# Products of two heads interleaved by row half, and six small moves in the order of a two-block transformer kernel

## The diff under test

- The level products of two heads, and the scores of window and near units, are issued alternately from the lower and the upper 64 rows instead of head by head. Memory units keep their order.
- The norm sum of two further phases (`up2_0_1_0` and `up2_1_1_0`, the first up product of the second feed-forward of each layer of the second stack) comes after the whole first slab product and not in its middle.
- ScalarE's split of one slab in window attention moves from unit 4 to unit 6, and its split 14 of the gated phase from after the near units to unit 6; VectorE's splits 12, 13 and 14 of that phase move as well, the last in two halves.
- In near attention TensorE weighs a unit before it turns the one before; VectorE's norm of a near unit is cut in two, with other work between at the end.
- In window units without a memory slab ScalarE copies the turned probabilities before the exponentials of the next unit.

```diff
--- before.py
+++ after.py
@@ -136,7 +136,7 @@
 NEAR_OUT = ((), (), (0,), (1,), (2,), (3,), (4,), (5,))
 ROPE_TILES = (8, 9, 0, 1, 2, 3, 4, 5, 6, 7)
 MEM_UNITS = (0, 3, 7, 8, 11, 12, 15, 16)
-MEM_SPLITS = {1: 2, 4: 3, 9: 4, 10: 5, 12: 6, 13: 7, 16: 8, 17: 9}
+MEM_SPLITS = {1: 2, 6: 3, 9: 4, 10: 5, 12: 6, 13: 7, 16: 8, 17: 9}
 OUT_FILL = {17: (0, 0, 4), 18: (0, 4, 8), 19: (1, 0, 4)}
 
 STEPS = [256, 128] + LEVELS
@@ -577,6 +577,14 @@
         cuts = [a] + [c for c in (BANK,) if a < c < b] + [b]
         return [(i // 2 * 2 + c // BANK, c % BANK, c - a, d - c) for c, d in zip(cuts, cuts[1:])]
 
+    def score_order(u):
+
+        pieces = [(i, piece) for i in range(u.nh) for piece in score_pieces(u, i)]
+        if u.kind == "memory":
+            return pieces
+        half = len(pieces) // 2
+        return [piece for pair in zip(pieces[:half], pieces[half:]) for piece in pair]
+
     def out_row(u):
         return o_all[:, u.j, :] if u.kind == "near" else tmp[:, u.f % 2, :]
 
@@ -887,7 +895,7 @@
                     first_out(q, 8, 12)
                 first = 1
             if rms is not None:
-                if p.norm == MID + 1:
+                if p.norm == MID + 1 or p.name in ("up2_0_1_0", "up2_1_1_0"):
                     slab(0, 0)
                     token_rms(rms)
                 else:
@@ -986,14 +994,13 @@
                 pe.wait_ge(s_read, u.n)
             if u.kind == "memory" and u.layer == 0:
                 pe.wait_ge(evac, EV0 + Q * (MEM_SLAB + 4))
-            for i in range(u.nh):
-                for bank, col, off, n in score_pieces(u, i):
-                    o, keys = ps[:, bank, col:col + n], u.k[i]
-                    if u.kind == "near":
-                        o = o.rearrange("p (r c) -> p r c", c=SLAB_C)
-                    else:
-                        keys = keys[:, off:off + n]
-                    last = pe.matmul(o, u.q[i], keys, start=True, stop=True)
+            for i, (bank, col, off, n) in score_order(u):
+                o, keys = ps[:, bank, col:col + n], u.k[i]
+                if u.kind == "near":
+                    o = o.rearrange("p (r c) -> p r c", c=SLAB_C)
+                else:
+                    keys = keys[:, off:off + n]
+                last = pe.matmul(o, u.q[i], keys, start=True, stop=True)
             last.then_inc(s_ready, 1)
 
         def turn_probs(u):
@@ -1091,17 +1098,18 @@
                             pe.wait_ge(vt_ready, NVT[f"gla{l}"] + 1)
                     elif 2 * j + half >= 3:
                         pe.wait_ge(a_read, places + 2 * j + half - 2)
-                    for hd in (2 * half, 2 * half + 1):
-                        lo, to = GLA_DK * (hd % 2), ps[:, level_bank(j, half) + hd % 2, :]
-                        if j == 0:
-                            for b in range(SB):
-                                last = pe.matmul(to[:, b * P:(b + 1) * P], gqk[lo:lo + GLA_DK, 2 + half, b * P:(b + 1) * P],
-                                                 gqk[lo:lo + GLA_DK, half, b * P:(b + 1) * P], start=True, stop=True)
-                            continue
-                        queries, keys = (dec[lo:lo + GLA_DK, s % 3, part, half, :] for part in range(2))
+                    heads = [(slice(GLA_DK * n, GLA_DK * (n + 1)), ps[:, level_bank(j, half) + n, :]) for n in range(2)]
+                    if j == 0:
+                        for b in range(SB):
+                            cols = slice(b * P, (b + 1) * P)
+                            for rows, to in heads:
+                                last = pe.matmul(to[:, cols], gqk[rows, 2 + half, cols], gqk[rows, half, cols],
+                                                 start=True, stop=True)
+                    else:
                         for c0, s0_, t0, w in level_products(STEPS[s], d):
-                            last = pe.matmul(to[:, c0:c0 + w], keys[:, s0_:s0_ + P],
-                                             queries[:, t0:t0 + w], start=True, stop=True)
+                            for rows, to in heads:
+                                last = pe.matmul(to[:, c0:c0 + w], dec[rows, s % 3, 1, half, s0_:s0_ + P],
+                                                 dec[rows, s % 3, 0, half, t0:t0 + w], start=True, stop=True)
                     last.then_inc(a_psum, 1)
 
             def turn_gated():
@@ -1210,9 +1218,9 @@
                 if n + 2 != NCB:
                     for m in NEAR_OUT[n]:
                         gated_out(l, m)
+                weigh(u)
                 if n and us[n - 1].last:
                     turn_out(us[n - 1])
-                weigh(u)
                 for t in NEAR_BLOCKS[n][1:]:
                     block(t)
             gated_out(l, 6)
@@ -1533,9 +1541,13 @@
             if us is not SECTIONS["window"]:
                 exponentials(us[0], 0)
             for n, u in enumerate(us):
+                alone = u.kind == "window" and n not in MEM_UNITS
+                if alone:
+                    take_turned(u, n)
                 if n + 1 < len(us):
                     exponentials(us[n + 1], n + 1)
-                take_turned(u, n)
+                if not alone:
+                    take_turned(u, n)
                 if us is SECTIONS["window"] and n in MEM_SPLITS:
                     split = MEM_SLAB + MEM_SPLITS[n]
                     split_high(split, split % 2, SLAB_T * P)
@@ -1768,7 +1780,8 @@
                     square(us[n - 1])
                 if n in (1, 2):
                     split(11 + n)
-            split(14)
+                if n == 6:
+                    split(14)
             square(us[-1])
             split(15)
 
@@ -2049,14 +2062,16 @@
             dve.tensor_tensor(out_sb(u).rearrange("p (h d) -> p h d", h=u.nh),
                               ps[:, u.o_bank, u.o_col:u.o_col + u.nh * u.d].rearrange("p (h d) -> p h d", h=u.nh),
                               rec[:, 0:u.nh].unsqueeze(2).to_broadcast([P, u.nh, u.d]), ALU.mult).then_inc(o_ready, 1)
-        def near_norm(u):
+        def near_var(u):
             dve.wait_ge(nss_done, u.nf + 1)
             dve.tensor_scalar(nvar[:], nss[:], 1.0 / (NA_HEADS * NA_D), EPS, ALU.mult, ALU.add).then_inc(nvar_done, 1)
+
+        def near_scale(u):
             dve.wait_ge(npow_done, u.nf + 1)
             dve.wait_ge(o_ready, u.n + 1)
             dve.tensor_scalar(out_row(u), out_row(u), npow[:], None, ALU.mult).then_inc(on_ready, 1)
 
-        def finish(u):
+        def finish(u, between=None):
 
             dve.wait_ge(ot_psum, u.f + 1)
             src = ps[:, u.ot_bank, u.ot_col:u.ot_col + u.ntile * P]
@@ -2066,6 +2081,8 @@
                 for s_, hi, lo, g in parts:
                     last = dve.tensor_scalar(hi, s_, g, None, ALU.mult)
                 last.then_inc(ot_hi, 1)
+                if between is not None:
+                    between()
                 dve.wait_ge(ot_hi, u.f + 1)
                 for s_, hi, lo, g in parts:
                     last = dve.scalar_tensor_tensor(out=lo, in0=s_, scalar=g, in1=hi.bitcast(F32), op0=ALU.mult,
@@ -2368,6 +2385,14 @@
             def split(n):
                 split_low(s0 + n, n % 2, SLAB_T * P)
 
+            def split_half(n, part):
+                dve.wait_ge(hi_done, s0 + n + 1)
+                w = slice(SLAB_T * P // 2 * part, SLAB_T * P // 2 * (part + 1))
+                low = dve.tensor_tensor(w_lo[:, n % 2, w], w_raw[:, n % 2, w], w_hi[:, n % 2, w].bitcast(F32),
+                                        ALU.subtract)
+                if part:
+                    low.then_inc(lo_done, 1)
+
             def factors(s):
                 dve.wait_ge(dec_done, NSTEP * l + s + 1)
                 d = dec[:, s % 3].rearrange("p a f s -> p (a f) s")
@@ -2472,7 +2497,10 @@
                 if n + 2 < len(us):
                     front(us[n + 2], n + 2)
                 if n and us[n - 1].last:
-                    near_norm(us[n - 1])
+                    near_var(us[n - 1])
+                    if n == len(us) - 1:
+                        split_half(14, 0)
+                    near_scale(us[n - 1])
                 if n == 0:
                     gate_out()
                 for t in NEAR_BLOCKS[n][:1]:
@@ -2485,16 +2513,17 @@
                     split(11)
                 if n == 1:
                     gate_low()
+                    split(12)
                 if n and us[n - 1].last:
-                    finish(us[n - 1])
+                    finish(us[n - 1], (lambda: near_var(us[-1])) if n == len(us) - 1 else None)
                 for t in NEAR_BLOCKS[n][1:]:
                     block(t)
-                if n in (1, 2):
-                    split(11 + n)
-            near_norm(us[-1])
-            split(14)
+                if n == 2:
+                    split(13)
+            near_scale(us[-1])
+            split_half(14, 1)
+            finish(us[-1])
             add(6)
-            finish(us[-1])
             add(7)
             split(15)
```

## What the kernel has to compute

```python
# first stack, layer 0
scores = jnp.einsum('bnqhgd,bnkhd->bnhgqk', qb, kb) * (ATTN_HEAD_DIM ** -0.5)      # d = 64, 16 heads
...
sc = jnp.einsum('bshd,bmhd->bhsm', mq, mk) * (MEM_HEAD_DIM ** -0.5)                # d = 128, 4 heads
...
# second stack, each layer
x = x + 0.5 * swiglu(rmsnorm(x, ffn1_norm), ffn1_wg, ffn1_wu, ffn1_wd)
proj = rmsnorm(x, mix_norm) @ w_in
s = jnp.einsum('bhrqd,bhrwkd->bhrqwk', qb, kb) * scale                             # d = 64, 8 heads
na_o = rmsnorm(merge_heads(na_o), na_gain)
...
inter = jnp.einsum('bhtd,bhde->bhte', qi * jnp.exp(b), state)
decay = jnp.exp(jnp.where(mask[:, :, None], b[:, :, :, None, :] - b[:, :, None, :, :], -jnp.inf))
a = jnp.einsum('bhtd,bhsd,bhtsd->bhts', qi, ki, decay)                             # d = 64, 4 heads
intra = jnp.einsum('bhts,bhse->bhte', a, vi)
...
x = x + jnp.concatenate([na_o, gla_o], axis=-1) @ w_out
x = x + 0.5 * swiglu(rmsnorm(x, ffn2_norm), ffn2_wg, ffn2_wu, ffn2_wd)
```

## Where the time went without the edit

| | before |
|---|---|
| median of 3 runs | 3330.42 us (3328.24 to 3338.75) |
| profiled execution, own time | 3328.08 us |
| profiled execution, span | 3326.3 us |
| TensorE matmuls busy | 3254.1 us (98%) |
| VectorE busy | 1785.0 us (54%) |
| ScalarE busy | 1139.4 us (34%) |
| GpSimd busy | 407.7 us (12%) |
| granted TensorE clock, mean | 0.994 |

### One profiled run, no edit

The page is one execution under the profiler, slowest core; times in us unless marked ns, Lnnn a source line. Parts: engine busy times, 40 slices in busy tenths (PEclk is TensorE's granted clock), DMA queues, the critical chain, the costliest instruction groups (busy, mean ns, idle before and its releaser), DMA issues. The chain is left out here.

```text
span 3326.3 us, 40522 instructions
## 1 busy us (share of the span) xinstructions
PE 3254.1 (98%) x15310; PEld 2666.1 (80%) x15310; DVE 1785.0 (54%) x1926; ACT 1139.4 (34%) x1315; POOL 407.7 (12%) x319
## 2 busy tenths in 40 slices
PE   8999999999899999999999999999999999999998
PEld 6787888877788888888877778888888877778887
DVE  7765534459653455534574654345444575664344
ACT  4453222249432222322342433224322342433221
POOL 1001000110100034000251120003000242120002
PEclk9999999999999999999999999999999999999999
DMA  4111222231122224232211122324222221122322
GB/s 148 66 56 57 104 98 101 93 116 70 64 89 100 101 89 133 82 108 92 98 64 51 41 99 79 111 87 129 98 92 100 90 75 51 51 76 95 107 84 81
DMA packets 46196, 293.19 MB, mean 88 GB/s; under 512 B 5424, under 2 KB 5936, under 8 KB 17936
## 3 DMA queue, kind: packets, MB, share of 16 engines
q1 hardware_dynamic: 44640, 287.04, 24.6%
q0 software_dynamic: 1456, 4.79, 0.9%
HBM read 289.70 MB, written 2.10 MB: 88 GB/s over the span
## 5 line engine op out<-in xcount | busy, mean ns | idle before, releaser
L1840 DVE TENSOR_TENSOR w_lo<-w_raw,w_hi 128x2048 fp32r<-128x2048 f32 (+1 forms) x287 | 670.7, 2337 | 240.6 <-ACT w_hi L1417 240.5
L877 PE MATMUL ps<-xg_hi,w_hi 128*128 128x512 f32 x1920 | 750.7, 391 | 0.6 <-DVE w_lo L1840 0.6
L877 PE MATMUL ps<-xg_lo,w_hi 128*128 128x512 f32 x1920 | 747.4, 389 | 0.0
L877 PE MATMUL ps<-xg_hi,w_lo 128*128 128x512 f32 x1920 | 747.2, 389 | 0.0
L1417 ACT ACTIVATE w_hi<-w_raw 128x2048 fp32r<-128x2048 f32 (+1 forms) x287 | 542.7, 1891 | 549.5 <-PE ps L877 357.6
L877 PE MATMUL ps<-hid_hi,w_hi 128*128 128x512 f32 x1216 | 473.4, 389 | 0.0
L877 PE MATMUL ps<-hid_hi,w_lo 128*128 128x512 f32 x1216 | 473.0, 389 | 0.0
L877 PE MATMUL ps<-hid_lo,w_hi 128*128 128x512 f32 x1216 | 473.0, 389 | 0.0
L877 PEld LDWEIGHTS ps<-xg_hi,w_hi 128*128 128x128 f32 x1920 | 360.9, 188 | 77.7 <-issue 3.0
L877 PEld LDWEIGHTS ps<-xg_lo,w_hi 128*128 128x128 f32 x1920 | 360.7, 188 | 76.5 <-issue 2.0
L877 PEld LDWEIGHTS ps<-xg_hi,w_lo 128*128 128x128 f32 x1920 | 360.6, 188 | 75.3
(11 more groups left out here) (356 smaller groups left out, 4052.6 us busy)
## 6 DMA issues: line engine op xcount, KB each, us to landing
w_raw<-up_dram SPq DMA_DIRECT2D x120, 1024.0 KB, 4.8
w_raw<-in_dram SPq DMA_DIRECT2D x42, 1024.0 KB, 4.9
w_raw<-down_dram SPq DMA_DIRECT2D x32, 1024.0 KB, 4.8
w_raw<-down_dram SPq DMA_DIRECT2D x32, 768.0 KB, 4.3
w_raw<-down_dram SPq DMA_DIRECT2D x32, 640.0 KB, 3.8
w_raw<-out_dram SPq DMA_DIRECT2D x14, 1024.0 KB, 4.8
w_raw<-out_dram SPq DMA_DIRECT2D x8, 768.0 KB, 4.4
w_raw<-memk_dram SPq DMA_DIRECT2D x4, 1024.0 KB, 4.9
```

The lines of the kernel that those rows point to most:

```text
L877: last = pe.matmul(to, (w_hi, w_lo)[wp][:, q, t:t + P], parts[xp], start=(k == 0 and m == 0), stop=(k == p.ktiles - 1 and m == 2))
L1840: dve.tensor_tensor(w_lo[:, q, 0:w], w_raw[:, q, 0:w], w_hi[:, q, 0:w].bitcast(F32), ALU.subtract)\
```

## Forecast, written ahead of the run

The prediction took TensorE, busy for 98% of the span, to bound the kernel. Net 21 us from products and 15 us from waits made 36 us of 3330, so 3294 us, with a range of 3278 to 3313.

## Measured

New time over old: 0.9857, so faster.

| | before | after |
|---|---|---|
| median | 3330.39 us (3328.24 to 3338.75, 4 runs) | 3283.08 us (3282.43 to 3285.07, 4 runs) |
| ratio after to before | | 0.9857, 95% interval 0.9846 to 0.9869 |
| profiled span | 3326.3 us | 3283.3 us |
| TensorE matmuls busy | 3254.1 us | 3229.6 us |
| VectorE / ScalarE busy | 1785.0 / 1139.4 us | 1785.4 / 1139.1 us |

The kernel is 47 us faster. The forecast was 36 us, 3294 us with a range of 3278 to 3313. One execution further down, of the kernel with all moves and no interleaving, took 6633.1 us, twice its other three (3300.9 to 3307.2 us); its cause is open, and it is left out of that kernel's time.

A forecast was written before the change was run, and what follows sets the result against it.

The forecast's parts named there:

- Both named sources: TensorE: shorter products with 64 input rows, net 21 us, and ended or shortened TensorE waits, 15 us.
- The level stage: Level calls: 2.75 to about 1.9 us, 22 calls, about 19 us; VectorE, busy 50.7 of 60 us, takes back 7.
- The scores: Attention scores: three-block window scores 2.25 to about 1.4 us, 7 us over eight units; shorter window and near scores 2 more.
- The norm sum: TensorE's wait for the norm sum, 5.3 us, should vanish behind the second block.
- the scaled rows and the split weights: TensorE's waits for scaled near rows, 6.5 us, and the out product's split weights, 4.5 us: 7 us taken together.
- The turned copy: TensorE's waits for turned probabilities, 5.5 us, of which 3 us were to go.
- The strongest rival: ScalarE's earlier turned copy lengthens bare window units, VectorE saturates in level stage, new waits exceed savings: 3342 us; slower: 0.02.

## Afterwards

### Why the prediction was right, and where its steps missed

The change made the kernel 47 us faster (3330.4 to 3283.1 us); 36 us were forecast, and the range of 3278 to 3313 us held the time. Both named sources were real and of like size. Products with 64 input rows, issued alternately from the two row halves, run in pairs (about 22 us), and stops of TensorE end with the moves (26 us by the ratio, 23 by the medians, in a kernel with the moves alone). By stages the 43 us between the two profiled executions are 13.0 in the two level stages, 13.6 in the window stage (from its first score to the first memory score), 14.0 in the two near stages behind the levels and 5.6 in the sections with the norm sums, less 3.2 for a later start and the rest.

**The main cause on the product side is pairing of the row halves.** A level call of 32 records fell from 2.82 to 2.06 us. When both heads were made to read the lower 64 rows, in the same order and to the same banks, a call took 3.83 us and the kernel 3329 us. The Trainium skill's page "TensorE: Matmul & The Clock Gate", section "Part 3: Packing small matmuls — row/col tiling", states that matmuls on different row groups run at the same time. The traces agree: 12 records were under way per 0.40 us from both halves, 6 from one.

**The level stage came out as forecast by two misses that cancel, which is luck.** The forecast took 0.85 us from each of 22 calls, 19 us, and gave back 7 because VectorE was busy for 50.7 of 60 us. Only 18 calls gained, 0.76 us each or 13.7 us: the four with 256-column products, which come in runs of two per row half, stayed at 9.4 us of busy time against 9.6. And VectorE gave back nothing that shows: with the levels interleaved alone it was busy for 52.5 of 60 us, still waited 7.3 us for TensorE in the stage, and the kernel was 11 us faster. The wrong step was to turn a busy share of 84% into a brake, when that engine's waits already showed who paced the stage: before, VectorE waited 12.0 us there for TensorE.

**The scores: 9 us were forecast, 6 came in the calls.** The forecast gave 7 us to the window units over three blocks of keys and 2 to the shorter window and near scores. The three-block units fell from 2.32 to 1.57 us, eight times, 6 us. The others gained nothing: 8 records took 1.14 us head by head and interleaved alike. In the time of the kernel with the scores interleaved alone only 1.3 us showed, while its window stage was 6.8 us shorter; that difference is not settled beyond a late start in the profiled execution.

**The norm sum: the forecast let its wait of 5.3 us vanish.** It vanished wherever the move was made. The move was not run by itself, but the two sections that hold it were 5.1 to 5.3 us shorter in a kernel with all the moves than in the kernel before and in one with the near section's moves alone.

**The near section was the largest miss: 7 us were forecast for the scaled rows and the split weights.** The near moves alone gave 15.5 us (3328.1 to 3312.6 us), and the two near stages 17.1. The waits for scaled rows (6.5 us), split weights (4.5) and the near half's last low parts (3.1) were all real stops and all ended, 14 us. I had left the third out and took only 7 of the 11 us of the other two, with no row for the discount.

**The turned copy: 3 of 5.5 us of waits for turned probabilities were forecast.** With ScalarE's copy moved ahead of the next exponentials, and one shifted weight split, the window stage shortened by 8.7 us, and the kernel by 6.8. The waits gave 5.3. The other 3.4 go with the clock, which the sum had left out: two waits in one stretch of 5 us, in which TensorE was busy for 1.48 us, were followed by 10.2 us at 1.2 GHz, and with the copy moved the clock stayed at 2.4 GHz. The Trainium skill's page "TensorE: Matmul & The Clock Gate", section "Part 1: The HAM clock gate (the "warmup" mystery)", says that recent activity of the engine decides its clock. The four kernels with the old copy order had the half clock in that place and the four with the new one did not.

**The strongest rival,** longer window units, a saturated VectorE and new waits for 3342 us, did not come: the window stage fell from 131.9 to 118.3 us, and the waits that grew behind the start are those for split weights, from 1.6 to 4.1 us in all, and for the first level factors, from 4.4 to 5.0 us.

### What to carry to other kernels

When two heads share a 128-row tile, issue their products in turn, one from each row half; the gain is in runs of three or more products per half. Take the waits of the engine that is busy for 98% at full value if the trace names one releaser and that work can be done earlier, and look at the granted clock just behind a cluster of them: in the window stage, moves that ended 5.3 us of waits gave 8.7. Compare stages and not only totals when the start of the execution varies by more than the effect.

### What the runs showed of the hardware that I had not expected

- Head-by-head order pairs as well, if the runs are short. Two products (four records) of one half and then two of the other took 1.14 us, the same as interleaved. In runs of three products the call took 2.32 us against 1.57, in runs of four 2.82 against 2.06. The Trainium skill's page "TensorE: Matmul & The Clock Gate", section "Part 3: Packing small matmuls — row/col tiling", says that matmuls start in program order. The measurement speaks against it. An estimate from the calls with both heads in one row half: 3.83 us for 32 records is 0.12 us per 128 columns, so 0.24 per 256 (the 64 full-height memory score records of 256 columns took 15.9 us, 0.25 each). In strict order the four records of the first half would start 0.24 us apart, the first of the other half with the fourth of them at the earliest, its last 0.72 us later; with the last record's 0.38 us that makes 1.8 us. Measured are 1.14. Which record went first can't be read from the trace.
- The first window score came between 109.2 and 115.9 us in eight profiled executions whose code up to there is the same. Most of that follows one coincidence near 27 us. There GpSimd starts an operation of 3.6 to 3.9 us on 128x2048 (`mem_sq<-mem_raw`), while VectorE runs three short ones of 0.43 us each (`rope_k`) ahead of the reciprocal that the first projection needs. In the kernel before GpSimd started at 27.47 us, after the last of the three had begun (27.19), and all three took 0.43 us. In the kernel after it started at 27.16, and the last, begun at 27.27, took 3.78 us. With the scores interleaved alone it started at 26.40, and the last two took 3.79 and 2.48 us. TensorE's wait for the scaled projection behind it was 0.2 us, 3.4 and 5.9 us in these three, and in all eight executions the earlier GpSimd started relative to these operations, the longer the wait. Why they take longer beside it no run here tests. In five of the eight, 3.4 or 6.8 us at 1.2 GHz followed the wait. A shift of under 1 us between two engines thus goes with a first score up to 6.7 us later.
